# A transformer step on one core: the order of splits, squares and evictions changed at six places

### What does this kernel compute?

```python
def _layer(x, pe, attend, ...):
    h = _rms_norm(x, g_mix)
    q, k, v, xb, yb, ga, gb = jnp.split(h @ w_in, SPLITS, axis=-1)
    ...
    att, kv_rows = attend(q, k, v)              # three groups of heads, dilated windows
    a_out = att.reshape(bsz, t, MERGE_WIDTH).astype(x.dtype) @ w_oa
    hr, conv_new, h_last = _conv_rglru(xb, ...) # convolution of width 4, then a linear scan
    b_out = (hr.astype(x.dtype) * jax.nn.gelu(yb)) @ w_ob
    x = x + (jax.nn.sigmoid(ga) * a_out + jax.nn.sigmoid(gb) * b_out) @ w_o
    x = x + jnp.square(jax.nn.relu(_rms_norm(x, g_mlp) @ w_up)) @ w_down
    x = x + jax.nn.sigmoid(_rms_norm(x, g_ple) @ w_ple_gate) * (pe @ w_ple_in)
```

### What does the change do?

In the first stage: four square buffers in place of two; h is scaled and split in two parts (columns 0 to 351, and 352 to 1055) in place of three; ScalarE's order of splits and evictions follows; stores of the embedding come ahead of the table copies; TensorE's attention starts after seven of eight evictions and waits for the eighth before the first square sum. At attention's end the last cached values take slots 4, 5, 6, 7 in place of 4, 5, 7, 8. After the recurrence, z tiles 0 to 2 are split inside `gb` 1 and tiles 4 to 7 inside `gb` 2, behind the weight's halves of those blocks. In `wo`, GpSimd adds the squares of block m one block later, behind the weight's low half. In unit 0, six of the twelve late low parts move behind the addition of product 5, and the weight sums of unit 1 stay behind all of them. The last gate block computes parts of 432, 384 and 240 columns one after the other, and each part's epilogue starts when its part is done.

```diff
...
-    sq = placed("x_sq", shared["hi_at"] + 2 * tile, [P, 2, T])
+    sq = [placed(f"x_sq{n}", at, [P, T]) for n, at in
+          enumerate((shared["hi_at"] + 2 * tile, shared["hi_at"] + 3 * tile, shared["lo_at"] + 2 * tile, shared["lo_at"] + 3 * tile))]
...
+    def span(y):
+        return slice(0, CH) if y == 0 else slice(CH, T)
...
         sp.wait_ge(x_loaded[KD - 1], 16)
         sp.wait_ge(S["bias_stored"], 16 * NG)
         for g in range(NG):
-            expand(g)
             store_pe(2 * g + 2)
             store_pe(2 * g + 3)
+            expand(g)
...
     def scalar(act):
         def square(k):
             act.wait_ge(x_loaded[k], 16)
-            if k >= 2:
-                act.wait_ge(S["sum_x"], k - 1)
-            act.activation(sq[:, k % 2], X[:, k], ACT.Square).then_inc(S["sq_x"], 1)
+            if k >= 4:
+                act.wait_ge(S["sum_x"], max(2, k - 3))
+            act.activation(sq[k % 4][:], X[:, k], ACT.Square).then_inc(S["sq_x"], 1)
         def evict_pin(m):
...
             act.wait_ge(S["ln_x"], c + 1)
             act.activation(rstd[:, part(c)], rstd[:, part(c)], ACT.Exp, scale=-0.5).then_inc(S["rs_x"], 1)
-        def split_h(c, k):
-            if (c, k) == (0, 0):
+        def split_h(y, k):
+            if (y, k) == (0, 0):
                 act.wait_ge(S["bias_psum"], 2 * NG)
                 act.wait_ge(S["p_lo"], PKD)
                 act.wait_ge(S["wp_lo"], PKD)
-            act.wait_ge(S["h"], KD * c + k + 1)
-            act.activation(act_hi[:, k, part(c)], X[:, k, part(c)], ACT.Copy).then_inc(S["h_hi"], 1)
+            act.wait_ge(S["h"], KD * y + k + 1)
+            act.activation(act_hi[:, k, span(y)], X[:, k, span(y)], ACT.Copy).then_inc(S["h_hi"], 1)
...
         evict_pin(3)
         log_mean(2)
         inverse_root(2)
-        n = 3
-        for m in range(4, KD):
-            for x in range(n, n + 3):
+        for m, first, end in ((4, 3, 6), (5, 6, 8), (6, 8, 10), (7, 10, 12)):
+            for x in range(first, end):
                 split_h(*divmod(x, KD))
-            n += 3
             evict_pin(m)
-        for x in range(n, NCH * KD):
+        for x in range(12, 2 * KD):
             split_h(*divmod(x, KD))
...
         def add_square(k):
             dve.wait_ge(S["sq_x"], k + 1)
             if k == 1:
-                dve.tensor_tensor(ssum[:], sq[:, 0], sq[:, 1], ALU.add).then_inc(S["sum_x"], 2)
+                dve.tensor_tensor(ssum[:], sq[0][:], sq[1][:], ALU.add).then_inc(S["sum_x"], 2)
             else:
                 dve.wait_ge(S["sum_x"], k)
-                dve.tensor_tensor(ssum[:], ssum[:], sq[:, k % 2], ALU.add).then_inc(S["sum_x"], 1)
-
-        def scale_h(c, k):
-            dve.wait_ge(S["rs_x"], c + 1)
-            dve.scalar_tensor_tensor(out=X[:, k, part(c)], in0=X[:, k, part(c)], scalar=vcol("g_mix", k), in1=rstd[:, part(c)],
+                dve.tensor_tensor(ssum[:], ssum[:], sq[k % 4][:], ALU.add).then_inc(S["sum_x"], 1)
+
+        def scale_h(y, k):
+            dve.wait_ge(S["rs_x"], NCH if y else 1)
+            dve.scalar_tensor_tensor(out=X[:, k, span(y)], in0=X[:, k, span(y)], scalar=vcol("g_mix", k), in1=rstd[:, span(y)],
                                      op0=ALU.mult, op1=ALU.mult).then_inc(S["h"], 1)
-        def split_h(c, k):
-            dve.wait_ge(S["h_hi"], KD * c + k + 1)
-            dve.tensor_tensor(act_lo[:, k, part(c)], X[:, k, part(c)], act_hi[:, k, part(c)].bitcast(F32),
+        def split_h(y, k):
+            dve.wait_ge(S["h_hi"], KD * y + k + 1)
+            dve.tensor_tensor(act_lo[:, k, span(y)], X[:, k, span(y)], act_hi[:, k, span(y)].bitcast(F32),
                               ALU.subtract).then_inc(S["h_lo"], 1)
         def copy_bias(n):
...
         column_sum(2)
         for m in range(4, KD):
             embed(m)
-        pe.wait_ge(S["pev"], KD)
+        pe.wait_ge(S["pev"], KD - 1)
         pe.wait_ge(S["ln_x"], NCH)
...
                     copy_out(cur, i - 4)
                 if 1 <= cur <= NSTEP and i == 3:
                     copy_out(cur - 1, PAIRS - 1)
-                if 0 < cur <= NSTEP and cur % NG != 1 and i in CACHED_AT:
-                    cached_values(cur - 1, CACHED_AT.index(i))
+                places = (4, 5, 7, 8) if cur < NSTEP - 1 else (4, 5, 6, 7)
+                if 0 < cur <= NSTEP and cur % NG != 1 and i in places:
+                    cached_values(cur - 1, places.index(i))
                 if cur == NSTEP and i in (5, 6, 7):
                     split_head(i - 5)
                 j, g = divmod(cur, NG)
...
             n = 6 * s + i
             if n == 0:
                 pe.wait_ge(S["ones_done"], 1)
+                pe.wait_ge(S["pev"], KD)
             pe.wait_ge(S["sq_hi_done"], n + 1)
             pe.wait_ge(S["sq_lo_done"], n + 1)
...
     rstd3 = placed("rstd3", lo_at[3] + tile, [P, T])
     psum, x2_dram, hid_dram = shared["psum"], shared["x2_dram"], shared["hid_dram"]
     U = Units()
+    LAST_PARTS = (slice(0, 432), slice(432, 816), slice(816, T))
     R = shared["R"]
     NB = NQ + len(R.sources)
...
                         ins = pe.matmul(ps[s][:, c, 0:CH], w[:, k], at, start=k == 0 and x is lo, stop=k == nk - 1 and w is wlo)
             ins.then_inc(S["mm"], 1)
+        def last_product(m):
+
+            s, b = slot["gt", m], block["gt", m]
+            whi, wlo = weights(b)
+            pe.wait_ge(S["wlo"], b + 1)
+            wait(pe, f"ev{s}", before["gt", m])
+            for c, part in enumerate(LAST_PARTS):
+                for k in range(KD):
+                    for w, x in ((whi, h3_lo), (whi, h3_hi), (wlo, h3_hi)):
+                        ins = pe.matmul(ps[s][:, c, 0:part.stop - part.start], w[:, k], x[k][:, part],
+                                        start=k == 0 and x is h3_lo, stop=k == KD - 1 and w is wlo)
+                ins.then_inc(S["gc"], 1)
+
         def column_sums():
             pe.wait_ge(S["ssq"], 2 * KD - 1)
...
             for k in range(nk):
                 if r == 0:
                     pe.wait_ge(S["op_lo"], {1: 4 * k + 1, 2: 4 * k + 2, 7: 4 * k + 3, 6: 4 * k + 4,
-                                            5: 17 + k, 3: 21 + 2 * k, 4: 22 + 2 * k}[m])
+                                            5: 17 + k, 3: 21 + k, 4: 25 + k}[m])
                 for w, x in ((whi, ol[o]), (whi, oh[o]), (wlo, oh[o])):
                     for q in range(2):
                         ins = pe.matmul(out[:, q], w[:, k], x[:, at + k, q * QT:(q + 1) * QT],
...
             elif name == "gt":
                 if m == 0:
                     feed()
-                product(name, m, h3_hi, h3_lo, "b_lo", aside=m == 1)
+                if m < KD - 1:
+                    product(name, m, h3_hi, h3_lo, "b_lo", aside=m == 1)
+                else:
+                    last_product(m)
     def scalar(act):
...
                     act.wait_ge(*since(name, before_it))
                     act.wait_ge(*since("tsum", 4 * (r - 1)))
                 if r in (1, 2):
-                    act.wait_ge(S["op_lo"], 20 + 4 * r)
+                    act.wait_ge(S["op_lo"], 24 + 2 * r)
             act.activation(c2(staged(r)[:, {1: 1, 6: 2, 7: 3, 3: 0}[m]]), chain(r, m), ACT.Copy).then_inc(S[f"e{m}"], 1)
         def square_hidden(r):
...
                 if m == KD - 1:
                     decay(m)
                     root(m)
-                    for k in range(3):
-                        split_z(k)
             elif name == "gb":
+                for k in {1: (0, 1, 2), 2: (4, 5, 6, 7)}.get(m, ()):
+                    split_z(k)
                 sig_b(m)
                 if m == 1:
-                    for k in range(3, KD):
-                        split_z(k)
+                    split_z(3)
             elif name == "bo":
                 if m == 4:
                     for k in range(4):
...
                     wait_evicted(act, name, m)
                     act.activation(hidden(m)[:], hidden(m)[:], ACT.Sigmoid).then_inc(S["sg"], 1)
                 else:
-                    for c in range(NCH):
-                        g = hidden(m)[:, c * CH:(c + 1) * CH]
+                    for c, part in enumerate(LAST_PARTS):
+                        g = hidden(m)[:, part]
                         act.wait_ge(S["gl"], c + 1)
                         act.activation(g, g, ACT.Sigmoid).then_inc(S["sg"], 1)
...
                 if m:
                     pool.wait_ge(S["ghi"], m + 1)
                     pool.tensor_tensor(g_lo[:], g_raw[:], g_hi[:].bitcast(F32), ALU.subtract).then_inc(S["glo"], 1)
-            elif name == "wo" and m < KD - 1:
-                add_squares(m)
+            elif name == "wo" and 0 < m < KD - 1:
+                add_squares(m - 1)
                 if m == KD - 2:
+                    add_squares(m)
                     piece_lo(0)
                     piece_lo(1)
...
                     if (r, m) == (0, 2):
                         for k in range(4):
                             operand_lo(3, k)
```

(42 more changed lines are left out.)

### What did one profiled run look like?

The page is one execution under the profiler, slowest core; times in us unless marked ns, Lnnn a source line. Parts: engine busy times, 40 slices in busy tenths (PEclk is TensorE's granted clock), DMA queues, the critical chain, the costliest instruction groups (busy, mean ns, idle before and its releaser), DMA issues.

```text
span 2048.4 us, 35464 instructions
## 1 busy us (share of the span) xinstructions
PE 2000.9 (98%) x14076; PEld 1955.8 (95%) x14076; DVE 1190.1 (58%) x1807; ACT 894.0 (44%) x1617; POOL 789.5 (39%) x623
## 2 busy tenths in 40 slices
PE   8999999999999999999999999999999899999998
PEld 6999999999999999999999999999999899999998
DVE  7444665665664524777511536676767667777654
ACT  6444444544442234666511235343435544444431
POOL 0111111111111122222221144455555999999830
PEclk9999999999999999999999999999999999999999
DMA  8125444344254321111111243334344655444132
GB/s 298 43 82 182 138 150 159 100 160 161 88 206 153 101 73 37 48 48 45 42 42 52 74 133 108 116 138 152 139 151 174 216 169 169 145 147 140 62 128 85
DMA packets 99817, 248.52 MB, mean 121 GB/s; under 512 B 22827, under 2 KB 35479, under 8 KB 97571
## 3 DMA queue, kind: packets, MB, share of 16 engines
q1 hardware_dynamic: 99652, 246.25, 35.9%
HBM read 193.70 MB, written 54.87 MB: 121 GB/s over the span
## 4 chain that ended last, share of the span: by engine, by line
PE 80%; POOL 8%; DVE 5%; ACT 2%; DMA 2%; issue 2%; SPq 0%; POOLq 0%; ACTq 0%; DVEq 0%
PE ps L1844 26%; PE ps L1245 24%; PE ps L1898 21%; POOL dn_lo L2292 4%; PE ps L1283 2%; PE ps L1324 2%; DMA dn_raw<-w_ds 1%; POOL dn_sum L2303 1%; PE ps L1315 1%; PE ps L1299 1%; POOL w_lo L2274 1%; POOL dn_raw L2310 1%; POOL dn_raw L2304 1%; POOL dn_sum L2301 1%; PE ps L1256 1%
## 5 line engine op out<-in xcount | busy, mean ns | idle before, releaser
L1245 PE MATMUL ps<-act_lo,w_hi 128*128 128x352 f32 x1056 | 351.5, 333 | 2.5 <-ACT pe_stage L313 2.4
L1245 PE MATMUL ps<-act_hi,w_lo 128*128 128x352 f32 x1056 | 340.3, 322 | 0.0
L1245 PE MATMUL ps<-act_hi,w_hi 128*128 128x352 f32 x1056 | 339.7, 322 | 0.0
L805 POOL TENSOR_TENSOR w_lo<-w_raw,w_hi 128x1024 fp32r<-128x1024 f32 (+1 forms) x44 | 104.7, 2380 | 566.2 <-ACT w_hi L831 566.2
L2274 POOL TENSOR_TENSOR w_lo<-w_raw,w_hi 128x1024 fp32r<-128x1024 f32 (+1 forms) x54 | 133.3, 2469 | 380.0 <-ACT w_hi L1960 380.0
L1245 PEld LDWEIGHTS ps<-act_lo,w_hi 128*128 128x128 f32 x1056 | 199.0, 188 | 4.4 <-ACT pe_stage L313 2.7
L1245 PEld LDWEIGHTS ps<-act_hi,w_hi 128*128 128x128 f32 x1056 | 199.8, 189 | 0.1
L1245 PEld LDWEIGHTS ps<-act_hi,w_lo 128*128 128x128 f32 x1056 | 198.7, 188 | 0.0
L1898 PE MATMUL ps<-op_lo,dn_hi 128*128 128x264 f32 x896 | 184.7, 287 | 10.3 <-POOL dn_lo L2292 5.7
L1898 PE MATMUL ps<-op_lo,up_hi 128*128 128x264 f32 x896 | 184.3, 287 | 7.7 <-issue 3.9
L2445 DVE TENSOR_TENSOR x_res<-x_res,ps 128x528 f32<-128x528 f32 x208 | 141.6, 699 | 77.4 <-PE ps L1898 76.4
(11 more groups left out here) (318 smaller groups left out, 4353.1 us busy)
## 6 DMA issues: line engine op xcount, KB each, us to landing
hid_raw<-hid_dram SPq DMA_DIRECT2D x56, 528.0 KB, 3.9
w_raw<-w_qkv SPq DMA_DIRECT2D x36, 512.0 KB, 5.1
hid_dram<-hid_stage SPq DMA_DIRECT2D x16, 1056.0 KB, 5.0
probs_bc<-probs_dram SPq DMA_DIRECT2D x8, 2048.0 KB, 9.8
up_raw<-w_us SPq DMA_DIRECT2D x32, 512.0 KB, 6.5
dn_raw<-w_ds SPq DMA_DIRECT2D x64, 256.0 KB, 3.6
hid_dram<-hid_stage SPq DMA_DIRECT2D x16, 792.0 KB, 3.5
kcache<-kc SPq DMA_DIRECT2D x16, 512.0 KB, 5.9
```

What stands on the lines that cost most here:

```text
L805: pool.tensor_tensor(w_lo[:, b % 2, 0:nk], w_raw[:, b % 2, 0:nk], w_hi[:, b % 2, 0:nk].bitcast(F32), ALU.subtract).then_inc(S["wlo"], 1)
L1245: ins = pe.matmul(pj[c][:, 0:CH], w[:, b % 2, k], x[:, k, c * CH:(c + 1) * CH], start=k == 0 and x is act_lo, stop=k == KD - 1 and w is w_lo)
```

### How long did it take before?

| what | before |
|---|---|
| time, median of 3 | 2053.8 us |
| profiled execution: time, span | 2050.31 us, 2048.4 us |
| PE busy (share of the span) | 2000.9 us (98%) |
| DVE, ACT, POOL busy | 1190.1 us (58%), 894.0 us (44%), 789.5 us (39%) |
| mean granted clock of PE | 0.995 |
| chain that ended last, by engine | PE 80%, POOL 8%, DVE 5%, ACT 2%, DMA 2%, issue 2% |

### Faster or slower?

The kernel now needs 1.3% less time.

The changed kernel takes 2026.18 us (median of 4, 2025.33 to 2026.53) against 2053.16 us for the kernel before (median of 4, 2051.47 to 2054.4): 27.0 us less. The ratio is 0.9869, with a 95% interval of 0.9851 to 0.9886. The profiled execution took 2026.53 us with a span of 2024.7 us, 23.7 us under the span before.

A forecast was written before the change was run, and what follows sets the result against it. TensorE, busy for 98% of the span, sets the time, so only its waits can be won back: 4.5 + 2 + 4 + 5 + 2.6 = 18 us off 2053.8 gives 2036 us, range 2030 to 2043.

The forecast's parts named there:

- The last block: Last gate block: with only the last 240 columns behind TensorE, a tail of 6.6 us becomes about 4: 2.6 us saved.
- The first stage: Start through the embedding: 3 us of TensorE's waits of 1.5 and 2.4 us, plus 1.5 us from fewer slow matmuls: 4.5 us.
- Unit 0: Six low parts behind VectorE's addition remove TensorE's wait of 3.89 us and slow matmuls after it: 5 us saved.
- Weight halves: TensorE's six waits for w_lo, 4.9 us, nearly all where z halves and squares stand ahead of the weight's halves: 4 us saved.
- Attention's end: One TensorE wait of 2.3 us at attention's end: pulling cached values one slot forward should save 2 us.
- The strongest way to the other side: Late low parts and weight sums stall units 0 and 1, late stores the embedding: all gains lost, 2056 us; slower 0.02.

The follow-up runs named there:

- the second: The changed kernel once more without an edit, beside the kernel before on another chip: 2024.76 us against 2052.79 us, ratio 0.9867.

### Why the gain was half again as large as predicted

The main cause of the measured 27.0 us is that TensorE no longer waits: the part of the span in which it is not busy fell from 47.5 to 27.6 us in the traced executions. The prediction had this mechanism and all its places but one, and summed them to 18 us; the range ended 4 us above the time. Two terms of the sum came out at half of what was measured, and two a little short.

**The last block: 2.6 us predicted, 5.0 us measured.** The step that failed was that the start of VectorE's epilogue of this block, at 2041.78, was read as the end of TensorE's work, so that 6.6 us of tail were seen. TensorE ended at 2039.2. In the 2.5 us between, VectorE finished block 6, which stood in its list behind the wait for block 7's product. The true tail was 9.2 us. With the old last block put back the changed kernel took 2031.15 us; with block 6's finish alone left ahead of the wait 2028.84 us; with both changes 2026.18 us. So moving the finish is worth 2.3 us and the unequal parts 2.7 us; the tails in the traces, 9.2, 6.7 and 3.9 us, give 2.5 and 2.8 us. The prediction's size for the parts was right; it missed the moved wait, one line of the diff.

**The first stage: 4.5 us predicted, 8.8 us measured with it put back.** Within the stage the sum held: TensorE's lead at the first square sum of attention was 4.4 us, since the waits of 1.5 and 2.4 us shrank to 0.7 us and nothing, and the matmuls behind the second one ran at a granted clock of 1.00 where it had been 0.88. The rest arose 1500 us later. At the turn from up to down TensorE waited 3.8 us for VectorE before, and 2.2 us after; the prediction put this wait at nothing, since it did not read that row. With the first stage alone put back, that wait was 4.0 us, the matmuls behind it took 0.64 to 0.78 us a pair where 0.41 us is usual, and the kernel took 2033.58 us against 2024.76 us on the same chip. The traces of the kernel before and of the changed one show less at the turn: TensorE's lead grew there by 1.6 us, from 17.0 to 18.6 us, and was 18.4 us at the first gate product. The matmuls behind the wait ran slow in both of them, and for longer with the first stage put back (a granted clock of 0.81 over 18 us, against 0.91 in the kernel before). So 8.8 us is the cost of putting the stage back, and of the traced gain the stage accounts for some 6 us. With unit 0 or the halves put back instead, the wait stayed at 2.2 us, though those shift the time as much. The rows show the link as far as VectorE: a load is used 0.8 us later after its issue, VectorE's list behind it falls 0.7 us back against TensorE's, GpSimd starts ahead of it, and VectorE's three low parts take 6.32 instead of 5.22 us. The Trainium skill, page "SBUF — State Buffer", section "SBUF: two separate sides", says that VectorE and GpSimd hold a shared pair of ports for a whole instruction, and that of two that need it the one that starts first gets it and the other blocks. The rows agree with that order: where GpSimd starts first (1573.05 before 1573.34) its first low part takes 0.98 us and VectorE's three 6.32 us, and where VectorE does (1567.78 before 1568.17) they take 1.46 and 5.22 us. What makes the load late is open.

**Unit 0: 5 us predicted, 5.4 us measured** (2031.60 us with the old order put back). The wait of 3.9 us and the slow matmuls behind it are gone, and the weight sums came in time: VectorE made the first at 1269.6 and TensorE did not wait for what hangs on it. The forecast that six low parts could go behind the addition without a new wait held.

**Weight halves: 4 us predicted, 4.7 us measured** (2030.83 us with z halves and squares in the old order). The waits add up to 4.4 us, and each costs a little more than its length, since the first three matmuls behind it took 0.75 or 0.76 us where 0.64 us is usual; TensorE came 5.5 us later to the first up product. The traced execution kept only 3.0 us of that to its end.

**Attention's end: 2 us predicted.** No kernel put it back alone. In the traces the lead grows from 4.2 us at attention's last square sum to 6.2 us at the first product behind it, 2.0 us, and the wait of 2.3 us is gone.

**The strongest way to the other side** was that the moved low parts, weight sums and stores stall later work. None of them did. A small giving back is seen only in the down stage, where TensorE, coming earlier, waits for GpSimd's low parts 6.9 us instead of 5.7 us.

**Putting the parts together:** 5.0 + 8.8 + 5.4 + 4.7 from the times and 2.0 from the traces are 25.9 us, of 27.0 us in the first comparison and 28.0 us in the second. That it comes so near is partly luck: the first, third and fourth of these are differences to a time from another comparison, in which the kernel before was 2.3 us slower, and each could be larger by as much. The traces of the kernel before and of the changed one add up by themselves: 4.4 us in the first stage, 1.8 us from there to the end of attention, 5.6 for the weight halves, 5.2 in unit 0, 1.4 from the turn to the first gate product and 5.3 in the tail are 23.7 us. The prediction's 18 us lacked 2.7 us of this in the tail, 1.6 us in the weight halves and 1.4 us at the turn. The other 3.3 us of the 27.0 us stay open: the traced execution of the kernel before took 2050.3 us and is one of its shorter ones (2048.8 to 2054.4 us in all), and none of its longer ones was traced.

### What carries over to other kernels?

The end of a stage is where its last matmul ends, not where the next engine's row begins: look for work that stands in the gap because of an engine's order, since one moved wait can be worth as much as a new tiling. Size each wait by itself, with the slow matmuls behind it, and read every wait of the view, those outside the diff too. A shift early in a program can change who comes first at a collision much later, so a reordering is worth measuring alone, with its effect looked for over the whole span.

### What did the runs show of the hardware?

TensorE's clock fell behind some waits and not behind others, and the length of the wait alone does not tell which. Behind waits of 2.44, 3.89 and 3.78 us in the kernel before the granted clock was 0.88 (43.3 to 57.2), 0.93 (1275 to 1300) and 0.91 (1585 to 1603), at the lower level for part of it; around waits of 2.27 and 2.34 us (995 to 1005, 654 to 664) it stays at 1.00. The same wait of 2.23 us at the turn was followed by 0.72 in one execution of the changed kernel and by 1.00 in another, on another chip, here in the windows view of both:

```profile
1574.00:1580.00 6.00, 6.00 (x40) 6.00 (x39) 1.67 (x1) 2.66 (x6) 4.41 (x6) 0.72 0.87 339
...
1574.00:1580.00 6.00, 6.00 (x51) 6.00 (x51) 2.48 (x2) 3.17 (x7) 5.61 (x8) 1.00 0.92 348
```

In 6.0 us TensorE ran 40 matmuls in the one and 51 in the other. Nearly equal waits in unit 0, 3.89 us in the kernel before and 3.86 us with the old order put back, were followed by 0.93 and 0.86 over 25 us each. So one and the same wait costs more in one execution than in another. The changed kernel, with fewer such waits, stands at 0.998 to 0.999 over all its executions and the kernel before at 0.993 to 0.996.

The load of 528 KB a tile at the turn took 7.3 and 7.5 us to its first use in the two kernels with the old first stage, and 6.6 to 6.8 us in the six with the new one, 1500 us after the stages differ. The cause was not found.
